# Moving the low-part subtractions of the weight ring from VectorE to GpSimd in the differential-attention stage

### What is the reference?

```python
h = rms_norm(x, lw['norm1_g']) * (1.0 + sc1) + sh1
proj = h @ lw['w_in']                       # 1024 -> 11264 columns
rq, rk, rv, rg, dq, dk, dv, gates = jnp.split(proj, split_at, axis=-1)
...
dq = rope(rms_norm(dq.reshape(B, L, 2 * DIFF_HEADS, DIFF_DH), lw['diff_qnorm_g']), pos)
dk = rope(rms_norm(dk.reshape(B, L, 2 * DIFF_HEADS, DIFF_DH), lw['diff_knorm_g']), pos)
# per head: two softmax maps
a = p[:, :, 0] - lam * p[:, :, 1]
diff_o = jnp.einsum('bhqk,bkhv->bqhv', a, v)
diff_o = (rms_norm(diff_o, lw['diff_subln_g']) * (1.0 - lam_init)).reshape(B, L, DIFF_W_V)
gate_ret, gate_diff = jnp.split(jax.nn.sigmoid(gates), 2, axis=-1)
merged = gate_ret * (ret_o @ lw['w_br_ret']) + gate_diff * (diff_o @ lw['w_br_diff'])
x = x + gt1 * (merged @ lw['w_out'])
h2 = rms_norm(x, lw['norm2_g']) * (1.0 + sc2) + sh2
x = x + gt2 * hierarchical_moe(h2, ...)
```

### What does the change do?

The 33 subtractions of the ring leave VectorE's list of steps. GpSimd makes them in order of the pieces, each as soon as its high part is there. The two block-query copies come after the second piece of Q1 and of GD0, and the four `o_lo` subtractions are placed between the last ring pieces. GpSimd's wait for VectorE's `lo_done` count ahead of the WO0 pieces falls away; it now waits for its own count ahead of the two copies.

```diff
--- before.py
+++ after.py
@@ -1913,20 +1913,21 @@
             pool.wait_ge(qB_zero, 1)
             pool.memset(ATs[:], 0.0).then_inc(ATs_zero, 1)
             pool.wait_ge(ATs_zero, 1)
-            def low_part_out(p):
-                n = piece_number("WO0", p)
-                pool.wait_ge(lo_done, n)
-                pool.wait_ge(hi_done, n + 1)
-                pool.tensor_tensor(lo[:, p], raw[:, p], hi[:, p].bitcast(F32), ALU.subtract).then_inc(lo_done, 1)
-
-            for i in range(2):
-                block_q(i)
-            for q in range(4):
-                pool.wait_ge(o_hi_done, q + 1)
-                pool.tensor_tensor(o_lo[:, q], o_raw[:, q], o_hi[:, q].bitcast(F32), ALU.subtract).then_inc(o_lo_done, 1)
-                if q > 0:
-                    low_part_out(q - 1)
-            low_part_out(3)
+            out_after = {("BR1", 2): 0, ("BR1", 3): 1, ("WO0", 0): 2, ("WO0", 1): 3}
+            for name in RING_GROUPS:
+                for p in range(4):
+                    n = piece_number(name, p)
+                    if n < 0:
+                        continue
+                    pool.wait_ge(hi_done, n + 1)
+                    pool.tensor_tensor(lo[:, p], raw[:, p], hi[:, p].bitcast(F32), ALU.subtract).then_inc(lo_done, 1)
+                    if (name, p) in out_after:
+                        q = out_after[name, p]
+                        pool.wait_ge(o_hi_done, q + 1)
+                        pool.tensor_tensor(o_lo[:, q], o_raw[:, q], o_hi[:, q].bitcast(F32), ALU.subtract).then_inc(o_lo_done, 1)
+                    if p == 1 and name in ("Q1", "GD0"):
+                        pool.wait_ge(lo_done, n + 1)
+                        block_q(int(name == "GD0"))
             for p in range(4):
                 pool.wait_ge(moe.hi0_done, p + 1)
                 pool.tensor_tensor(moe.lo0[p][:], moe.raw0[p][:], moe.hi0[p][:].bitcast(F32), ALU.subtract).then_inc(moe.lo0_done, 1)
@@ -2269,11 +2270,6 @@
                     his, los = (x[:, :, SEQ:].rearrange("p h (j c) -> p h j c", c=32) for x in (his, los))
                 dve.tensor_tensor(los, src, his.bitcast(F32), ALU.subtract).then_inc(job_free("O", i, t), 1)
 
-            def low_part(name, p):
-                n = piece_number(name, p)
-                dve.wait_ge(hi_done, n + 1)
-                dve.tensor_tensor(lo[:, p], raw[:, p], hi[:, p].bitcast(F32), ALU.subtract).then_inc(lo_done, 1)
-
             constants_ready()
             for s in range(STEPS * len(DIFF_GROUPS)):
                 name, m = place(s)
@@ -2319,10 +2315,6 @@
                         lambdas()
                     elif 7 <= m <= 15 and m % 2:
                         rotate(*norm, (m - 7) // 2)
-                if m == 3:
-                    low_part(name, 3)
-                elif m in (8, 13, 18) and name != "BR1":
-                    low_part(RING_GROUPS[group(name) + 1], (m - 8) // 5)
                 if name == "BR1" and m == 0:
                     for t in range(NT):
                         bank_done(dve, "BR0", t)
```

### What does the profiler show before the change?

One profiled execution on the slowest core, in us unless ns is written; L12 is line 12 of the kernel. 1 busy time (PEld: TensorE's weight loads), 2 busy tenths in 40 slices (PEclk: granted clock), 3 DMA queues, 4 the chain that ended last, 5 costly groups with the idle time before them and its releaser, 6 DMA issues.

```text
span 1612.1 us, 21319 instructions
## 1 busy us (share of the span) xinstructions
PE 1501.3 (93%) x7820; PEld 1124.7 (70%) x7820; DVE 821.2 (51%) x1424; ACT 651.0 (40%) x1069; POOL 274.6 (17%) x164
## 2 busy tenths in 40 slices
PE   5999999999999999999999899998999799999981
PEld 3775777577757775778777677776787578877771
DVE  3332341234123412221676767654365699988984
ACT  5322212231223122312445445544223378888871
POOL 1341134113411341133000000000222100000002
PEclk9999999999999999999999999999999699999995
DMA  9524452445244524432441254156630699999985
GB/s 347 154 77 144 154 172 78 144 154 172 78 144 154 171 79 144 144 93 79 161 131 53 79 171 131 46 160 213 204 118 36 233 316 394 394 392 384 387 309 208
DMA packets 158091, 290.31 MB, mean 180 GB/s; under 512 B 15083, under 2 KB 40859, under 8 KB 157733
## 3 DMA queue, kind: packets, MB, share of 16 engines
q1 hardware_dynamic: 154246, 278.47, 50.8%
q0 software_dynamic: 3744, 10.49, 1.8%
HBM read 251.55 MB, written 40.52 MB: 181 GB/s over the span
## 4 chain that ended last, share of the span: by engine, by line
PE 33%; DMA 9%; DVE 4%; issue 3%; ACT 2%; SPq 1%; POOL 0%; DVEq 0%; POOLq 0%; ACTq 0%
PE pj L93 8%; PE pj L95 8%; PE pj L94 8%; DMA m_raw<-w 6%; PE d_B L2472 1%; PE d_B L2491 1%; PE d_B L2499 1%; PE d_B L2533 1%; DMA ring_raw<-w_out 1%; ACT m_hi L1394 1%; DMA ring_raw<-w_br_diff 1%; PE d_B L1569 1%; PE d_B L2481 1%; PE d_B L2460 1%; PE d_B L2510 1%
## 5 line engine op out<-in xcount | busy, mean ns | idle before, releaser
L93 PE MATMUL pj<-ring_hi,hT_hi 128*128 128x512 f32 x880 | 369.5, 420 | 7.5 <-DVE hT_lo L689 3.1
L95 PE MATMUL pj<-ring_hi,hT_lo 128*128 128x512 f32 x880 | 346.2, 393 | 0.0
L94 PE MATMUL pj<-ring_lo,hT_hi 128*128 128x512 f32 x880 | 345.2, 392 | 0.0
L479 POOL TENSOR_TENSOR ring_lo<-ring_raw,ring_hi 128x1024 fp32r<-128x1024 f32 x79 | 190.8, 2416 | 547.2 <-ACT ring_hi L545 547.2
L545 ACT ACTIVATE ring_hi<-ring_raw 128x1024 fp32r<-128x1024 f32 x79 | 83.5, 1059 | 421.8 <-DMA ring_raw<-w_in 357.0
L1473 DVE TENSOR_TENSOR m_lo<-m_raw,m_hi 128x1024 fp32r<-128x1024 f32 x188 | 224.5, 1222 | 24.5 <-ACT m_hi L1394 21.7
L93 PEld LDWEIGHTS pj<-ring_hi,hT_hi 128*128 128x128 f32 x880 | 166.8, 190 | 61.9 <-issue 29.2
L1394 ACT ACTIVATE m_hi<-m_raw 128x1024 fp32r<-128x1024 f32 x188 | 194.4, 1058 | 27.3 <-DMA m_raw<-w 24.2
L95 PEld LDWEIGHTS pj<-ring_hi,hT_lo 128*128 128x128 f32 x880 | 166.1, 189 | 37.0
L94 PEld LDWEIGHTS pj<-ring_lo,hT_hi 128*128 128x128 f32 x880 | 167.2, 190 | 28.6 <-issue 1.0
L736 DVE SCALAR_TENSOR_TENSOR r_S<-r_S,g,r_sm 128x512 f32<-128x512 f32 x64 | 45.3, 745 | 123.6 <-PE r_sm L986 123.6
(11 more groups left out here) (342 smaller groups left out, 2352.8 us busy)
## 6 DMA issues: line engine op xcount, KB each, us to landing
m_raw<-w SPq DMA_DIRECT2D x188, 512.0 KB, 10.8
ring_raw<-w_in SPq DMA_DIRECT2D x72, 512.0 KB, 3.8
r_S<-state_ret SPq DMA_DIRECT2D x64, 256.0 KB, 4.6
r_ada_raw<-w_ada SPq DMA_DIRECT2D x16, 1024.0 KB, 6.8
o_state_s<-r_S SPq DMA_DIRECT2D x64, 256.0 KB, 4.7
a_raw<-w_ada SPq DMA_DIRECT2D x8, 1024.0 KB, 12.2
ring_raw<-w_in SPq DMA_DIRECT2D x32, 256.0 KB, 3.2
ring_raw<-w_br_ret SPq DMA_DIRECT2D x16, 512.0 KB, 4.1
```

Source lines behind the costliest of these rows:

```text
L93: pe.matmul(out, s_hi, m_hi, start=start, stop=False)
L94: pe.matmul(out, s_hi, m_lo, start=False, stop=False)
L95: return pe.matmul(out, s_lo, m_hi, start=False, stop=stop)
L479: pool.tensor_tensor(lo[:, p], raw[:, p], hi[:, p].bitcast(F32), ALU.subtract).then_inc(lo_done, 1)
```

### How fast was the old version?

| | us |
|---|---|
| median of 3 runs | 1615.8 (1613.96 to 1617.41) |
| the profiled execution: time, span | 1613.96, 1612.1 |
| busy in the span: PE, DVE, ACT, POOL | 1501.3, 821.2, 651.0, 274.6 |
| stage from 765 to 1180 us, busy of 415: PE, DVE, ACT, POOL | 393.9, 257.5, 183.3, 24.3 |
| 890 to 930 us, busy of 40: PE, DVE, ACT, POOL | 34.8, 28.8, 17.3, 0.0 |
| granted TensorE clock, 765 to 1180 us | 0.99 |

### Did it help?

The kernel now needs 0.58% more time.

The changed kernel takes 1625.86 us (median of 5 runs, 1623.75 to 1627.8), the kernel before 1615.8 us beside it: a ratio of 1.0058, with a 95% interval of 1.0046 to 1.0072. It is 10 us slower.

The account below looks back on a forecast made before the run. TensorE was taken to set the pace from 765 to 1180 us. A direct gain of 1.8 us against about 2 us of collisions meant no distinguishable change: 1616.0 us, range 1611.5 to 1620.5 us.

Parts of the forecast that it names:

- low parts would not be late: Stage 765 to 1180 us: GpSimd nearly idle, no matmul waited for a low part, so the longer subtraction is covered.
- the collision and the amount that returns to VectorE: Two-SBUF-operand VectorE instructions beside GpSimd subtractions: if half of 33 cost 1.75 us each, 29 of 40 us return.
- how much of it reaches the end: Rotations around 890 to 915 us: one or two collisions of 1.75 us each reach the end, about 2 us.
- The gain: Of 40 us taken from VectorE, 0.68 and 1.12 us lie on the last-ending chain: about 1.8 us, perhaps 2.5.
- The strongest way to the other side: Collisions reach the end at four more combinations and rotations TensorE waits for, 1.75 us each: 1623 us; slower 0.21.

### Why the forecast of no change was wrong

The change moved 33 subtractions of 128x1024 from VectorE (1.22 us each) to GpSimd (about 2.4 us each). 1616.0 us was forecast, with 1611.5 to 1620.5 us as the range; it took 1625.86 us, 10 us more than before.

**The main cause.** While a GpSimd subtraction ran, VectorE's instructions with two SBUF inputs stood still until it ended. Some of them started in the middle of VectorE's norms and rotations of the key and query rows, which TensorE waits for; two of the new waits were followed by a stretch at TensorE's lower clock. Six of the 33 subtractions, those that start around 810 to 831 us and 893 to 929 us, made the loss: with these six alone on GpSimd and 27 left on VectorE the kernel took 1625.38 us, ratio 1.0062; with the same six on GpSimd but held back until the last rotation was done, 1615.59 us, ratio 0.9995. With all 33 on GpSimd and only those six held back it took 1616.89 us, ratio 1.0011 (0.9997 to 1.0025). The total of GpSimd's work and the slower engine are thereby excluded as the cause, and so is the order of its list: with that order alone the ratio was 1.0009 (0.9994 to 1.0024).

**Right: low parts would not be late.** It was said that no matmul would wait for a low part because of the longer subtraction. In the changed kernel none of the 33 made TensorE wait. There were limits to this slack: held back until the first query rotations were done, the first one of the next group made TensorE wait 4.3 us.

**Right: the collision and the amount that returns to VectorE.** From a single instruction, an addition of 0.69 us that took 2.44 us beside a GpSimd subtraction, it was worked out that 29 of the 40 us saved would come back, if half of the 33 cost 1.75 us each. 35.6 us did (781.0 us of VectorE expected without the moved work, 816.6 us measured). The half was a guess, and it held: in the trace of the changed kernel 15 of the 33 have a VectorE instruction behind them that took 0.7 to 2.2 us longer than its like, 27 us together. The Trainium skill's page "SBUF — State Buffer", section "Who interferes with whom", has this as an exclusive lock: a VectorE instruction with two SBUF inputs and a GpSimd instruction that reads SBUF exclude each other for a whole instruction, and the first to start wins. This case's trace agrees: a step on 128x40 numbers that takes 0.20 us began 0.04 us after a GpSimd subtraction, took 2.40 us and ended 0.05 us after it, while 64 reductions out of PSUM took 28.3 us after 28.4.

**Wrong: how much of it reaches the end.** This term of the sum was put at one or two collisions of 1.75 us, 2 us in all, and only around 890 to 915 us, where the chain that ended last ran through VectorE. Six subtractions alone made it 9.2 us. Three things were missed.

- The stretch from 809 to 833 us. VectorE was taken to matter only where TensorE was seen to wait for it, and there the waits of before show nothing for TensorE's matmuls. But VectorE's second rotated key tile was ready at 819.52 us and TensorE loaded it at 819.57 us: a dependency that is just met shows no wait of the matmuls. Two collisions, 2.2 and 2.4 us, now came ahead of it and a third, 2.1 us, ahead of the last tile. TensorE waited 4.2 us in three places, and the stretch grew by 6.3 us.
- The price of one. In the rotations and the chain of small norm steps nearly every VectorE instruction has two SBUF inputs, so a subtraction that starts there nearly always hits, and close to its start: VectorE lost 2.0 to 2.2 us each time, not 1.75 us. And a subtraction follows ScalarE's copy of the high part, whose step in the fixed list (the eighth and thirteenth of twenty) lies inside the norm and rotations of the row groups. That they would meet there could be read from the code, though not to the microsecond, since the copy also waits for its weights to land.
- TensorE's clock, which the sum put at nothing. In the changed kernel the granted clock fell to its lower level, 1.2 GHz, for 3.4 us behind the 2.5 us wait that ended at 818 us and again behind the 4.4 us wait that ended at 903 us. Matmuls then started 0.43 us apart instead of 0.23, which makes about 1.6 us each time, an estimate: 3 of the 6.3 and 2.9 us that the two places lost. With the six moved alone, 13.6 us at this level followed the waits in the same two places, and TensorE's busy time was 1507.3 us against 1501.3; with the six held back there was none in these places.

The changed kernel's waits of TensorE for VectorE were 4.2 us for the key rows, new, and 6.7 us for the softmax tiles, up from 5.2. How much the clock adds to the total is less sure than to the two places: short stretches at the lower level come and go elsewhere too. The profile of before has one at 769 us, which two of the seven others share, and its busy time of 1501.3 us is low even beside the 1504.1 to 1504.4 us of kernels that lost little or nothing.

**The gain shows in one stretch only.** 1.8 us were forecast for freeing VectorE. Between 890 and 922 us, where VectorE sets the pace, the three kernels with the collisions moved away gained 1.6 to 2.0 us on the kernel before, each in one profile. As a total it does not show: the best of them stands at 0.9995 of the time before, with an interval that includes 1.

**The strongest way to the other side, 1623 us,** was this mechanism at four more places, 1.75 us each, and slower was given a chance of 0.21. It had the right cause, and without the clock: with the six moved alone four collisions made 9.2 us, 2.3 us each. With the other 27 subtractions moved, and these six left on VectorE, the kernel was 3.5 us slower (1.002). What of those 27 costs that was not taken apart. The two parts, 9.2 and 3.5 us, come to more than the 10 us of both, and their intervals allow the sum to be anything from 8 to 18 us.

### What carries over to other kernels?

Before work moves to GpSimd, list what VectorE does while it will run: here an instruction with two SBUF inputs that started behind GpSimd's stood until its end, even one of 40 numbers per partition, and those that read PSUM did not. Price the move by where each instruction starts in the dependent chain, not by an average, and check the slack of that chain by the times of producer and consumer, since a wait that is only just avoided is in no list of waits. Add what TensorE's clock may cost behind each new wait. If a move collides, start GpSimd's instruction at another time before giving the move up: here one wait on a counter for six of 33 instructions brought back about 9 us.

### What did the runs show that was not expected?

Length does not protect an instruction: a scalar_tensor_tensor on 128x40 numbers went from 0.20 to 2.40 us. Nor was the effect confined to two SBUF tiles as inputs. With twelve subtractions delayed, an integer tensor_scalar with one SBUF input of 128x20 numbers and an SBUF output started 0.19 us into one and took 2.22 us, where its neighbours took 0.18 (timeline of GpSimd and VectorE):

```profile
985.44 0.18 DVE L130 TENSOR_SCALAR d_so<-d_so 128x20 int32<-128x20 int32 x1
985.46 2.39 POOL L1926 TENSOR_TENSOR ring_lo<-ring_raw,ring_hi 128x1024 fp32r<-128x1024 f32 x1
985.65 2.22 DVE L132 TENSOR_SCALAR d_so<-d_so 128x20 int32<-128x20 int32 x1
987.91 0.18 DVE L135 SCALAR_TENSOR_TENSOR d_so<-d_so 128x20 f32<-128x20 f32 x1
```

It works the other way too: GpSimd's subtraction, 2.39 us alone, took up to 2.91 us in the changed kernel, when VectorE's instruction had come first.
